# A hybrid encoder layer: retention's GroupNorm moved from VectorE to ScalarE and GpSimd

## The edit

Before, VectorE formed (o - mean) times gate out of PSUM in four pieces, and GpSimd multiplied the result by 1/std at the end of the same step. Now GpSimd also makes -mean/std; ScalarE reads PSUM in four pieces, with 1/std as scale and -mean/std as bias, in the next step between two copies; GpSimd multiplies by the gate after that, and the transpose of the result moves in SyncE's list from the end of step s to step s+1, behind the transposes of the attention output. Four small tiles (lve4 and others) move to another place in memory.

```diff
@@ tensor_program
                 pe.wait_ge(a_V, s + 1)
-                pe.wait_ge(v_gn, s + 1)
+                pe.wait_ge(a_gn, s + 1)
@@ scalar_program
             def gate_tanh(s):
                 if s >= 2:
-                    act.wait_ge(v_gn, s - 1)
+                    act.wait_ge(g_mix, s - 1)
...
+            def gn_normalise(s):
+
+                R = rows_of(tile_of(s))
+                act.wait_ge(p_o, s + 1)
+                act.wait_ge(g_gnb, s + 1)
+                if s >= 1:
+                    act.wait_ge(g_mix, s)
+                for h in range(4):
+                    hs = slice(h * 128, (h + 1) * 128)
+                    ins = act.activation(on[0:R, hs], PB[B_O][0:R, hs], AF.Identity, bias=gnb[0:R, h:h + 1], scale=grs[0:R, h:h + 1])
+                ins.then_inc(a_gn, 1)
...
                     sq_copy(s + 1)
+                if s >= 1:
+                    gn_normalise(s - 1)
+                if nxt:
                     skv_copies(s + 1)
...
+            gn_normalise(NS - 1)
             for fc in range(8):
                 relu(0, fc)
@@ vector_program
             def gn_stats(s):
                 dve.wait_ge(p_o, s + 1)
+                if s >= 1:
+                    dve.wait_ge(g_gnb, s)
...
-            def gn_gate(s):
-                R, p = rows_of(tile_of(s)), s % 2
-                dve.wait_ge(v_gmv, s + 1)
-                dve.wait_ge(v_gate, s + 1)
-                if s >= 1:
-                    dve.wait_ge(g_mix, s)
-                for h in range(4):
-                    hs = slice(h * 128, (h + 1) * 128)
-                    ins = dve.scalar_tensor_tensor(on[0:R, hs], PB[B_O][0:R, hs], gmv[0:R, h, 0:1], gw[p][0:R, hs],
-                                                   op0=ALU.subtract, op1=ALU.mult)
-                ins.then_inc(v_gn, 1)
...
                     gate(s + 1)
-                if s < NS:
-                    gn_gate(s)
                 if s >= 1:
                     residual(s - 1)
@@ gpsimd_program, gn_rstd
                 if s >= 1:
-                    pool.wait_ge(g_mix, s)
+                    pool.wait_ge(a_gn, s)
+                TT(gnm[0:R, :], gmv[0:R, :, 0], C("neg", R), op=ALU.mult)
                 TT(gve[0:R, :], gmv[0:R, :, 1], C("epsg_s" if s == 0 else "epsg", R), op=ALU.add).then_inc(g_gve, 1)
                 pool.wait_ge(g_gve, s + 1)
                 TT(grs[0:R, :], gve[0:R, :], C("nhalf", R), op=ALU.pow).then_inc(g_grs, 1)
+                pool.wait_ge(g_grs, s + 1)
+                TT(gnb[0:R, :], gnm[0:R, :], grs[0:R, :], op=ALU.mult).then_inc(g_gnb, 1)
@@ gpsimd_program, mix
-                pool.wait_ge(v_gn, s + 1)
-                pool.wait_ge(g_grs, s + 1)
+                pool.wait_ge(a_gn, s + 1)
+                pool.wait_ge(v_gate, s + 1)
...
-                TT(h4(mix_tm[0:R, :]), h4(on[0:R, :]), grs[0:R, :].unsqueeze(2).broadcast_to([R, 4, 128]),
-                   op=ALU.mult).then_inc(g_mix, 1)
+                TT(mix_tm[0:R, :], on[0:R, :], gw[p][0:R, :], op=ALU.mult).then_inc(g_mix, 1)
...
                 state_scale(s)
+                if s >= 1:
+                    mix(s - 1)
...
                     ln_bias(s - 2)
-                mix(s)
+            mix(NS - 1)
@@ sync_program
                     o_transposes(s - 1)
+                if s >= 1:
+                    mix_transpose(s - 1)
                 if s + 1 < NS:
                     sq_transposes(s + 1)
...
-                if s < NS:
-                    mix_transpose(s)
```

More of the change, by code:

```diff
@@ L27 @@
 for _n, _w in [("cm", 512), ("dv", 4), ("dv_s", 4), ("epsg", 4), ("epsg_s", 4), ("gc", 4), ("gc_s", 4),
-               ("nhalf", 4), ("epsl", 1)]:
+               ("nhalf", 4), ("neg", 4), ("epsl", 1)]:
     CT[_n] = (_off, _w)
@@ L78, in make_tables @@
     put("nhalf", np.full((128, 4), -0.5))
+    put("neg", np.full((128, 4), -1.0))
     put("epsl", np.full((128, 1), LN_EPS / ALPHA ** 2))
@@ L208, in build_nc @@
         lmv4 = sb("lmv4", [128, 4, 2], F32)
[L209 to L212, removed]
         nh4 = sb("nh4", [128, 4], F32)
@@ L264, in build_nc @@
         grs = sb1("grs", [128, 4], F32)
+        gnm = sb1("gnm", [128, 4], F32)
+        gnb = sb1("gnb", [128, 4], F32)
         on = sb1("on", [128, 512], F32)
@@ L298, in build_nc @@
         lst4 = sb("lst4", [128, 4, 2, 6], F32)
+        lve4 = sb("lve4", [128, 4], F32)
+        lrs4 = sb("lrs4", [128, 4], F32)
+        mrs4 = sb("mrs4", [128, 4], F32)
+        nmr4 = sb("nmr4", [128, 4], F32)
         d_ctab, d_cms, d_gn, d_ln1, d_ln2, d_sink, d_xc = (sem(n) for n in ("d_ctab", "d_cms", "d_gn", "d_ln1", "d_ln2", "d_sink", "d_xc"))
@@ L314, in build_nc @@
         d_x1T = pair("d_x1T")
-        (g_xs0, g_init, g_sink, g_q, g_k, g_S, g_lve, g_lrs0, g_lrs, g_lnw, g_x1, g_ts, g_gve, g_grs, g_mix, g_qtm0, g_qtm, g_kS,
+        (g_xs0, g_init, g_sink, g_q, g_k, g_S, g_lve, g_lrs0, g_lrs, g_lnw, g_x1, g_ts, g_gve, g_grs, g_gnb, g_mix, g_qtm0, g_qtm, g_kS,
          g_os, g_hT, g_e1, g_e2, g_e3, g_rs2, g_w2) = (sem(n) for n in (
-             "g_xs0", "g_init", "g_sink", "g_q", "g_k", "g_S", "g_lve", "g_lrs0", "g_lrs", "g_lnw", "g_x1", "g_ts", "g_gve", "g_grs",
+             "g_xs0", "g_init", "g_sink", "g_q", "g_k", "g_S", "g_lve", "g_lrs0", "g_lrs", "g_lnw", "g_x1", "g_ts", "g_gve", "g_grs", "g_gnb",
              "g_mix", "g_qtm0", "g_qtm", "g_kS", "g_os", "g_hT", "g_e1", "g_e2", "g_e3", "g_rs2", "g_w2"))
@@ L322, in build_nc @@
             "p_proj", "p_sc", "p_o", "p_kv", "p_ss", "p_pv", "p_op", "p_up", "p_dn"))
-        (a_gcol, a_wo, a_sq, a_V, a_kvf, a_v, a_th, a_Sb, a_ex, a_sexp, a_lnn, a_x1bf, a_hr, a_n2) = (sem(n) for n in (
-            "a_gcol", "a_wo", "a_sq", "a_V", "a_kvf", "a_v", "a_th", "a_Sb", "a_ex", "a_sexp", "a_lnn", "a_x1bf",
+        (a_gcol, a_wo, a_sq, a_V, a_kvf, a_v, a_th, a_Sb, a_ex, a_sexp, a_lnn, a_gn, a_x1bf, a_hr, a_n2) = (sem(n) for n in (
+            "a_gcol", "a_wo", "a_sq", "a_V", "a_kvf", "a_v", "a_th", "a_Sb", "a_ex", "a_sexp", "a_lnn", "a_gn", "a_x1bf",
             "a_hr", "a_n2"))
-        (v_rq, v_rk, v_sr, v_sq, v_sk, v_skf, v_mx, v_nm, v_den, v_rden, v_pvn, v_mask, v_S, v_gst, v_gmv, v_gate, v_gn, v_oadd,
+        (v_rq, v_rk, v_sr, v_sq, v_sk, v_skf, v_mx, v_nm, v_den, v_rden, v_pvn, v_mask, v_S, v_gst, v_gmv, v_gate, v_oadd,
          v_lst, v_lmv, v_lst2, v_st2, v_w2, v_yadd, v_y) = (sem(n) for n in (
              "v_rq", "v_rk", "v_sr", "v_sq", "v_sk", "v_skf", "v_mx", "v_nm", "v_den", "v_rden", "v_pvn", "v_mask", "v_S", "v_gst",
-             "v_gmv", "v_gate", "v_gn", "v_oadd", "v_lst", "v_lmv", "v_lst2", "v_st2", "v_w2", "v_yadd", "v_y"))
+             "v_gmv", "v_gate", "v_oadd", "v_lst", "v_lmv", "v_lst2", "v_st2", "v_w2", "v_yadd", "v_y"))
         s_ph2 = sem("s_ph2")
@@ L1163, in gn_rstd @@
                 TT(grs[0:R, :], gve[0:R, :], C("nhalf", R), op=ALU.pow).then_inc(g_grs, 1)
+                pool.wait_ge(g_grs, s + 1)
+                TT(gnb[0:R, :], gnm[0:R, :], grs[0:R, :], op=ALU.mult).then_inc(g_gnb, 1)
             def mix(s):
-                R = rows_of(tile_of(s))
-                pool.wait_ge(v_gn, s + 1)
-                pool.wait_ge(g_grs, s + 1)
+                R, p = rows_of(tile_of(s)), s % 2
+                pool.wait_ge(a_gn, s + 1)
+                pool.wait_ge(v_gate, s + 1)
                 if s >= 1:
                     pool.wait_ge(d_mr[(s - 1) % 2], 16 * ((s - 1) // 2 + 1))
-                TT(h4(mix_tm[0:R, :]), h4(on[0:R, :]), grs[0:R, :].unsqueeze(2).broadcast_to([R, 4, 128]),
-                   op=ALU.mult).then_inc(g_mix, 1)
+                TT(mix_tm[0:R, :], on[0:R, :], gw[p][0:R, :], op=ALU.mult).then_inc(g_mix, 1)
             def sample_queries():
```

## What the kernel has to compute

```python
def retention_out(o, g, gn_w):
    """Per-head GroupNorm then swish gate. o (b,t,h,dv) f32; g (b,t,RET_W)."""
    mu = o.mean(-1, keepdims=True)
    var = jnp.square(o - mu).mean(-1, keepdims=True)
    on = ((o - mu) * lax.rsqrt(var + GN_EPS)).reshape(b, t, RET_W) * gn_w
    return (jax.nn.silu(g.astype(jnp.float32)) * on).astype(g.dtype)
```

## Where the time went without the edit

| | |
|---|---|
| time, median of 3 | 937.66 us |
| the profiled execution's time | 936.63 us |
| its span, slowest of 8 cores | 934.8 us |
| PE busy | 761.8 us (81%) |
| DVE busy | 431.4 us (46%) |
| POOL busy | 439.8 us (47%) |
| ACT busy | 255.8 us (27%) |
| first stage | up to about 375 us of the span |

### One profiled run, no edit

The page is one execution under the profiler, slowest core; times in us unless marked ns, Lnnn a source line. Parts: engine busy times, 40 slices in busy tenths (PEclk is TensorE's granted clock), DMA queues, the critical chain, the costliest instruction groups (busy, mean ns, idle before and its releaser), DMA issues.

```text
span 934.8 us, 14271 instructions; the slowest of 8 cores (924.8 to 934.8 us)
## 1 busy us (share of the span) xinstructions
PE 761.8 (81%) x4272; PEld 369.0 (39%) x4272; DVE 431.4 (46%) x949; ACT 255.8 (27%) x578; POOL 439.8 (47%) x521
## 2 busy tenths in 40 slices
PE   1357698878888886566898999999999999988990
PEld 0123243344434433233443455554555544544430
DVE  0122678888888888411211122221222212377786
ACT  0023433545353434123121211112111121133312
POOL 6122356675667568474132433333333333255555
PEclk9977899999999999698987999999999999999995
DMA  8999755668666659861359305420054200011113
GB/s 114 164 207 164 162 113 107 121 135 149 134 134 126 143 107 98 108 119 35 37 67 157 46 1 68 68 46 1 1 68 68 46 1 1 1 73 69 46 46 135
DMA packets 151674, 81.37 MB, mean 87 GB/s; under 512 B 111856, under 2 KB 139536, under 8 KB 151600
## 3 DMA queue, kind: packets, MB, share of 16 engines
q1 hardware_dynamic: 120080, 49.33, 24.6%
q0 software_dynamic: 31520, 31.13, 24.1%
HBM read 71.44 MB, written 9.47 MB: 87 GB/s over the span
## 4 chain that ended last, share of the span: by engine, by line
PE 60%; DMA 10%; issue 9%; DVE 8%; SPq 5%; POOL 4%; ACT 3%; DVEq 0%; POOLq 0%; ACTq 0%
PE pb L583 23%; PE pb L565 21%; PE pb L381 12%; DMA yacc<-ck 2%; DMA x1T<-x1bf 2%; DMA qkT<-qk_tm 2%; DMA PT<-P 2%; DMA skT<-sqk_tm 1%; PE pb L538 1%; DVE on L950 1%; SPq L1417 1%; POOL qk_tm L1098 1%; DVE lst L999 1%; DVE rA L836 1%; DVE yacc L961 1%
## 5 line engine op out<-in xcount | busy, mean ns | idle before, releaser
L1289 POOL TENSOR_TENSOR hT<-hr 128x384 bf16<-128x384 bf16 (+2 forms) x160 | 156.6, 985 | 282.1 <-ACT hr L741 271.8
L381 PE MATMUL pb<-WA,xT 128*128 128x512 bf16 (+3 forms) x816 | 192.8, 387 | 68.5 <-DMA WA<-w_in 23.1
L565 PE MATMUL pb<-x1T,WA 128*128 128x384 bf16 (+2 forms) x1120 | 211.2, 350 | 26.4 <-ACT hr L741 26.4
L741 ACT ACTIVATE hr<-pb 128x384 bf16<-128x384 f32 (+2 forms) x160 | 82.0, 516 | 354.3 <-PE pb L565 341.5
L990 DVE TENSOR_TENSOR yacc<-yacc,pb 128x512 f32<-128x512 f32 (+1 forms) x102 | 69.4, 686 | 199.4 <-PE pb L583 199.4
L565 PEld LDWEIGHTS pb<-x1T,WA 128*128 128x128 bf16 x1120 | 111.6, 100 | 124.1 <-issue 40.7
L381 PEld LDWEIGHTS pb<-WA,xT 128*128 128x128 bf16 (+1 forms) x816 | 79.5, 104 | 158.3 <-issue 99.3
L583 PE MATMUL pb<-WB,hT 128*128 128x512 bf16 (+1 forms) x544 | 121.1, 383 | 3.5 <-DVE yacc L990 3.5
L583 PE MATMUL pb<-WA,hT 128*128 128x512 bf16 (+1 forms) x544 | 119.5, 379 | 0.0
L583 PEld LDWEIGHTS pb<-WB,hT 128*128 128x128 bf16 (+1 forms) x544 | 53.3, 98 | 69.2 <-issue 7.7
L583 PEld LDWEIGHTS pb<-WA,hT 128*128 128x128 bf16 (+1 forms) x544 | 53.2, 98 | 64.1 <-issue 1.5
(11 more groups left out here) (126 smaller groups left out, 761.6 us busy)
## 6 DMA issues: line engine op xcount, KB each, us to landing
yacc<-xp SPq DMA_DIRECT2D x16, 512.0 KB, 4.9
y_p<-yacc SPq DMA_DIRECT2D x16, 512.0 KB, 2.7
WA<-w_up POOLq DMA_DIRECT2D x14, 512.0 KB, 7.6
WA<-w_in POOLq DMA_DIRECT2D x5, 1024.0 KB, 30.1
xb<-xp POOLq DMA_DIRECT2D x16, 256.0 KB, 4.5
WA<-w_down POOLq DMA_DIRECT2D x8, 512.0 KB, 6.5
WB<-w_down POOLq DMA_DIRECT2D x8, 512.0 KB, 6.3
yacc<-w_out POOLq DMA_DIRECT2D x1, 2048.0 KB, 41.9
```

Source lines behind the costliest of these rows:

```text
L381: ins = pe.matmul(PB[BANK[name]][0:R, 0:c1 - c0], lhsT=xT[s % 2][:, kc, 0:R], rhs=w_in_sb(name)[:, kc, :], start=(kc == 0), stop=(kc == 7))
L565: ins = pe.matmul(PB[up_bank(fc)][:, 0:ncol], lhsT=wup(bi, fc // 2)[:, kc, fc % 2 * 128:fc % 2 * 128 + 128], rhs=x1T[b][:, kc, :], start=( ...
L741: act.activation(hr[n % 2][:, 0:ncol], PB[up_bank(fc)][:, 0:ncol], AF.Relu).then_inc(a_hr, 1)
L1289: TT(hT[u % 2][:, fc, 0:ncol], hr[n % 2][:, 0:ncol], hr[n % 2][:, 0:ncol], op=ALU.mult).then_inc(g_hT, 1)
```

## Expected

VectorE's in-order list, handed on to TensorE, was taken to bound each 18.6 us token-mixing step. A gain of 1.0 us less 0.25 us left 0.75 us in some 13 steps, 10 us: 927.5 us, range 920 to 936.

## Measured

The kernel now needs 3.5% more time.

The change made the kernel slower: 969.65 us (median) against 937.84 us, a ratio of 1.0353 (95% interval 1.0313 to 1.0392). The profiled execution took 969.58 us, its slowest core spanned 968.0 us.

The account below looks back on a forecast made before the run.

Parts of the forecast that it names:

- the price of that move: Mix transpose placed later in SyncE's list: no cost counted per ordinary token-mixing step, only 1 to 2 us at stage end.
- the gain from relieving VectorE: Token-mixing stage: 1.0 us a step from removing VectorE's four GroupNorm products, 0.75 us after the 0.25 us taken off.
- The four products of VectorE hold the chain for 1.12 us, so 1.0 us a step is gained.: Token-mixing step: without the GroupNorm products the residual add follows the gate at once, its second half waiting a little.
- the 10 us: Total forecast gain: 0.75 us in each of some 13 token-mixing steps.
- The transpose of the mix may cost 1 to 2 us at the end of the stage, and saves as much in one step.: Mix transpose behind the attention output's: 1 to 2 us lost at stage end, about that saved where transposes were the chain.
- the strongest way to end slower: Mix transpose and value products' wait delay the projection: 0.5 us longer each step, 944 us; chance of slower overall 0.07.
- ScalarE's four pieces cost 1.16 us.: Early in each step, after the sq copy: priced like ScalarE's four decayed copies of the same shape, 1.16 us.
- TensorE's value products will wait 0.9 to 1.0 us, and that is swallowed.: Value products wait for ScalarE's pieces; TensorE's later 1.73 us idle, waiting for VectorE's rotary products, should absorb the delay.
- The moved gate product costs VectorE 0.25 us.: Each step: VectorE's earlier 128x4 product meets GpSimd's moved gate product of 1.03 us; 0.25 us taken off the gain.

## Looking back

### Why the prediction was wrong

The main cause is the place of one transfer in SyncE's in-order list of transposes. The change moved the mix's transpose from the end of a step to a place ahead of the transposes of queries, keys, probabilities and the next input tile. There its 1.34 us became part of a loop that joins one step to the next: input tile, projection, row maxima, attention output, transposes, next input tile. The median of 104 steps (13 on each of the eight cores) went from 18.58 to 20.03 us. With that move alone, and no work moved between engines, the kernel before became slower by a ratio of 1.0261 (1.0185 to 1.0337); with the change whole it was 1.0353; and with the change whole but the mix's transpose ahead of the attention output's, 1.0033 (1.0002 to 1.0065).

Two steps of the prediction failed: the price of that move, put at nothing in the ordinary step, which turned the result into a loss; and the gain from relieving VectorE, which did not come even without the loss. Point by point:

- **The four products of VectorE hold the chain for 1.12 us, so 1.0 us a step is gained.** This step failed. The products were on the chain, but a second path, the loop through the queue of transposes, lay 0.8 us behind it, and the prediction did not price that path. Leaving the products out of the kernel before, with nothing in their place, brought a ratio of 0.999 (0.9963 to 1.0017), so at most 3 to 4 us of the 10 us. The step read in its trace fell only from 18.57 to 18.30 us: the input tile bounded it, and the loop had grown as well, because a rotary sum of VectorE now ran beside a GpSimd product and took 0.66 us instead of 0.23.
- **The transpose of the mix may cost 1 to 2 us at the end of the stage, and saves as much in one step.** This step failed, and it is the one that made the kernel slower. The transpose costs its slot in each step: the loop went to 19.88 us, where the step had been 18.57. The prediction did name the right mechanism as the strongest way to end slower, the next input tile pushed past the start of the projection, but with 0.5 us a step and 944 us. It was 1.3 us a step: 1.47 us more between the attention output's transposes and the input tile's, and 0.60 us more ahead of them from the row-maximum product below, less the 0.8 us to spare. On top came the clock: of the 104 projections that open these steps 34, instead of 7, took 4 us or more where 2.76 is usual. With the order alone changed, steps without such a slow projection mostly grew by only 0.5 us on the core that had most of them, but 53 of the 104 projections were slow.
- **ScalarE's four pieces cost 1.16 us.** They took 1.51 us, 0.35 us more. The decayed copies that they were priced by have a scale from memory, the pieces a scale and a bias; they also write f32 instead of bf16, and no run separates the two. The Trainium skill, ScalarE: Activation LUTs, in "What ACT_TABLE_LOAD costs", gives about 93 ns for each pointer operand; four more of them are an estimated 0.37 us by that page, and the rows agree with 0.35 us.
- **TensorE's value products will wait 0.9 to 1.0 us, and that is swallowed.** Right in kind: they waited 1.24 us, and TensorE's later wait for the rotary products fell from 1.73 to 0.97 us.
- **The moved gate product costs VectorE 0.25 us.** The direction was right, the size was 0.71 us, of which 0.60 reached the transposes: GpSimd's product takes 1.27 us, not 1.03, and VectorE's 128x4 row-maximum product ran 0.87 us beside it instead of 0.16. With only 4 of its 512 columns multiplied, and the mix's transpose ahead of the attention output's, the ratio was 0.9993 instead of 1.0033, with overlapping intervals.

The Trainium skill, SBUF — State Buffer, in "Who interferes with whom", says that a VectorE instruction with two inputs in SBUF contends with a GpSimd instruction that reads SBUF, over a pair of ports that only one of them can hold. The traces agree: the row-maximum product ends when GpSimd's product ends (260.51 + 0.87 = 261.38 and 260.09 + 1.27 = 261.36), and so, within 0.1 us, does the rotary sum of the kernel before without the four products (242.77 + 0.66 = 243.43 and 242.29 + 1.05 = 243.34).

What stays open: how the remaining 10 us of the slowdown at the end of the stage and behind it split up was read from one profile each, of different cores, and was not tried by itself. Which waits bring TensorE back at the lower clock stays open too.

### What to carry to other kernels

Before pricing work that leaves the critical engine, find the second path: look at when each other input of the instruction that ends the wait was ready, and cap the gain by that slack; a transposed tile is ready at its landing (here 3.2 us after its issue), not at the end of its row in the queue (1.2 us). An in-order queue of transfers that feeds the next step is an engine like any other: a transfer that nobody needs soon belongs where the queue idles, and one placed ahead of urgent ones costs its slot in every round. When work is moved in time, ask whom it now meets: VectorE's small operations with both inputs in SBUF were stretched by GpSimd products that they had never met before.

### What the runs showed of the hardware

A VectorE operation on 128x4 elements went from 0.16 us to 0.87 us, and one on 128x64 from 0.23 to 0.66 us, beside a GpSimd product, and each ended with that product. The same 16 projection matmuls took 2.76 us at a granted clock of 1.00 and 4.19 and 4.45 us at 0.58 and 0.54, and the wait just before did not decide it: 3.52 us of waiting ended at 1.00, 2.15 us at 0.54. Of the 104 such groups that open a step on the eight cores 7 were slow in the kernel before, 34 with the change and 53 with the order of the transposes changed alone. A GpSimd product of 128x512 took 1.03 us with one factor broadcast along each head and 1.27 us with two full factors.
